# Softmax scores of the first block moved from chunk starts to chunk middles, behind values and turn

### What does this kernel compute?

```python
def sliding_window_attention(q, k, v, sinks):
    ...
    s = jnp.einsum('bnqhgd,bnkhd->bnhgqk', qb, kk).astype(jnp.float32) * (D ** -0.5)
    ...
    s = jnp.where(valid[None, :, None, None], s, -1e30)
    ...
    p = jax.nn.softmax(jnp.concatenate([s, sink], axis=-1), axis=-1)[..., :-1]
    o = jnp.einsum('bnhgqk,bnkhd->bnqhgd', p.astype(v.dtype), vv)
    return o.reshape(B, S, H * D)

def hybrid_layer(x, c_act, positions, ...):
    mod = c_act @ w_mod + b_mod
    ...
    proj = h @ w_in
    ...
    a_out = sliding_window_attention(aq, ak, av, sinks) * jax.nn.silu(ag)
    ...
    r_out = rms_norm(r).reshape(B, S, RET_W) * jax.nn.silu(rg)
    ...
    g_out = rms_norm(g, gla_norm_gain).reshape(B, S, GLA_W) * jax.nn.silu(gg)
    y = jnp.concatenate([a_out, r_out, g_out], axis=-1) @ w_out
    return x + gate * rms_norm(y, post_gain)
```

### What was edited?

The eight scores move from points 30, 32, ... 44 to 31, 33, ... 45. Turns (33 to 47) and values (35 to 48) keep theirs. Where they meet at one point, TensorE's order becomes values j-2, turn j-1, score j; before, it was turn, then values, with the score alone half a chunk earlier. ScalarE copies the turned half out ahead of the exponentials and of the head norm's roots. VectorE takes the denominator, the copy of the turned half, the maximum and then the head scales.

```diff
-SCORE_AT = [30 + 2 * j for j in range(8)]
+SCORE_AT = [31 + 2 * j for j in range(8)]
 TURN_AT = [33 + 2 * j for j in range(8)]
 VALUE_AT = [35 + 2 * j for j in range(7)] + [48]
...
+                if at in TURN_AT:
+                    transposed(it, TURN_AT.index(at))
                 if at in SCORE_AT:
                     exponentials(it, SCORE_AT.index(at))
                 if at in HEAD_SUM_AT:
                     head_root(it, HEAD_SUM_AT.index(at))
...
-                if at in TURN_AT:
-                    transposed(it, TURN_AT.index(at))
...
+                if at - 1 in SCORE_AT:
+                    denominator(it, SCORE_AT.index(at - 1))
+                if at in TURN_AT:
+                    transposed(it, TURN_AT.index(at))
+                if at in SCORE_AT:
+                    maximum(it, SCORE_AT.index(at))
                 if at in HEAD_SUM_AT[1::2]:
                     n = HEAD_SUM_AT.index(at)
                     head_scale(it, n - 1)
                     head_scale(it, n)
-                if at in SCORE_AT:
-                    maximum(it, SCORE_AT.index(at))
-                if at - 1 in SCORE_AT:
-                    denominator(it, SCORE_AT.index(at - 1))
-                if at in TURN_AT:
-                    transposed(it, TURN_AT.index(at))
...
+                if at in VALUE_AT:
+                    values(it, VALUE_AT.index(at))
+                if at in TURN_AT:
+                    turn_probs(it, TURN_AT.index(at))
                 if at in SCORE_AT:
                     score(it, SCORE_AT.index(at))
-                if at in TURN_AT:
-                    turn_probs(it, TURN_AT.index(at))
-                if at in VALUE_AT:
-                    values(it, VALUE_AT.index(at))
```

### What did one profiled run look like?

The page is one execution under the profiler, slowest core; times in us unless marked ns, Lnnn a source line. Parts: engine busy times, 40 slices in busy tenths (PEclk is TensorE's granted clock), DMA queues, the critical chain, the costliest instruction groups (busy, mean ns, idle before and its releaser), DMA issues.

```text
span 3985.4 us, 61376 instructions
## 1 busy us (share of the span) xinstructions
PE 3701.6 (93%) x22388; PEld 2990.2 (75%) x22388; DVE 2124.2 (53%) x3355; ACT 1725.2 (43%) x2899; POOL 1777.2 (45%) x1288
## 2 busy tenths in 40 slices
PE   4999999999997899888999999999899899999997
PEld 3867767777775777667888997887777778887886
DVE  5546546556456576667224654336567673245234
ACT  2355355354354454554224453335455552243233
POOL 1544435344343422335445885554322354455444
PEclk8999999999998999989999999999999999999998
DMA  6433434333423321112322453322221223222322
GB/s 252 132 122 127 145 118 137 126 137 132 140 103 106 110 69 54 59 54 90 100 95 91 154 173 100 95 95 81 94 69 54 68 81 95 93 92 95 95 95 100
DMA packets 127221, 421.32 MB, mean 106 GB/s; under 512 B 17280, under 2 KB 19104, under 8 KB 126368
## 3 DMA queue, kind: packets, MB, share of 16 engines
q1 hardware_dynamic: 121488, 410.09, 31.4%
q10 hardware_dynamic: 5520, 8.34, 0.6%
HBM read 397.40 MB, written 6.29 MB: 101 GB/s over the span
## 4 chain that ended last, share of the span: by engine, by line
PE 54%; DVE 7%; ACT 3%; issue 2%; POOL 0%; DMA 0%; SPq 0%; ACTq 0%; DVEq 0%; POOLq 0%
PE lin L2674 30%; PE lin L2683 15%; PE bankO L2799 2%; PE lin L2932 2%; PE bankT L2741 2%; DVE x L2319 1%; DVE tmp L2285 1%; DVE y L2318 1%; PE scores L2774 1%; DVE h_lo L2308 1%; DVE staged L2297 1%; ACT whi L1904 1%; PE lin L2816 1%; PE lin L2704 0%; PE scores L2775 0%
## 5 line engine op out<-in xcount | busy, mean ns | idle before, releaser
L1885 POOL TENSOR_TENSOR wlo<-late_raw,whi 128x512 fp32r<-128x512 f32 x456 | 642.5, 1432 | 766.6 <-PE lin L2683 498.6
L1885 POOL TENSOR_TENSOR wlo<-wraw,whi 128x512 fp32r<-128x512 f32 x452 | 636.3, 1431 | 713.3 <-PE lin L2683 497.8
L2674 PE MATMUL lin<-h_hi,whi 128*128 128x512 f32 (+1 forms) x1896 | 714.9, 384 | 48.9 <-ACT f L2198 12.6
L2674 PE MATMUL lin<-h_lo,whi 128*128 128x512 f32 (+1 forms) x1896 | 701.5, 377 | 0.0
L523 POOL TENSOR_TENSOR wlo<-wraw,whi 128x512 fp32r<-128x512 f32 x260 | 356.4, 1392 | 465.7 <-PE lin L1168 280.2
L2674 PE MATMUL lin<-a_hi,whi 128*128 128x512 f32 (+1 forms) x1280 | 472.1, 376 | 11.9 <-ACT tmp L2207 7.9
L2674 PE MATMUL lin<-a_lo,whi 128*128 128x512 f32 (+1 forms) x1280 | 469.3, 374 | 0.0
L2674 PEld LDWEIGHTS lin<-h_hi,whi 128*128 128x128 f32 x1896 | 368.5, 194 | 133.6 <-issue 24.7
L1904 ACT ACTIVATE whi<-late_raw 128x1024 fp32r<-128x1024 f32 x228 | 239.1, 1057 | 516.5 <-PE lin L2674 411.3
L1904 ACT ACTIVATE whi<-wraw 128x1024 fp32r<-128x1024 f32 x226 | 237.3, 1057 | 499.0 <-PE lin L2674 416.0
L2683 PE MATMUL lin<-h_hi,wlo 128*128 128x512 f32 (+1 forms) x1896 | 439.3, 375 | 1.2 <-POOL wlo L1885 0.7
(11 more groups left out here) (381 smaller groups left out, 6428.1 us busy)
## 6 DMA issues: line engine op xcount, KB each, us to landing
wraw<-in_w SPq DMA_DIRECT2D x332, 512.0 KB, 3.5
late_raw<-in_w SPq DMA_DIRECT2D x212, 512.0 KB, 3.5
mod_ring<-in_w_ada SPq DMA_DIRECT2D x96, 512.0 KB, 4.6
mod_ring<-in_w_mod SPq DMA_DIRECT2D x32, 512.0 KB, 4.7
tmp<-tmp SPq DMA_DIRECT2D x224, 64.0 KB, 2.0
first_ring<-in_w_mod SPq DMA_DIRECT2D x16, 512.0 KB, 16.5
wraw<-in_dft_tokens SPq DMA_DIRECT2D x16, 512.0 KB, 3.6
late_raw<-in_dft_tokens SPq DMA_DIRECT2D x16, 512.0 KB, 3.6
```

Of the source, the lines that this page charges most:

```text
L1885: last = nc.gpsimd.tensor_tensor(wlo[:, s, half], raw_chunk[r][:, half], whi[:, s, half].bitcast(F32), ALU.subtract)
L2674: last = nc.tensor.matmul(bank[s][:, 0:p.w], whi[:, s, k * P:(k + 1) * P], h[:, k, 0:p.w], start=(k == 0 and h is parts[0]), stop=False)
```

### How long did it take before?

| | |
|---|---|
| median of three runs | 3984.42 us (3980.23 to 3987.14) |
| profiled execution, span | 3985.4 us |
| mean granted TensorE clock | 0.974 |
| PE busy | 3701.6 us (93%) |
| DVE, ACT, POOL busy | 2124.2, 1725.2, 1777.2 us |
| normalising on POOL, one step | 1.89 us, x32 |

### What did the forecast say?

TensorE was taken to set the time. To the kernel before were added 34 us of head-norm waits and 3 us for the shorter way from score to turn, less 6 us given back: +31 us, 4015 us, range 3998 to 4032.

### Did it help?

Slower: a run takes 1.2% more time than it did.

The changed kernel takes 4030.20 us (median of four runs, 4023.97 to 4034.09), the kernel before 3982.32 us in the same comparison (3973.21 to 3987.14). The ratio is 1.0117, interval [1.0099, 1.0135]: 1.2% slower, about 47 us. The forecast was +31 us, 4015 us, in a range of 3998 to 4032 us. In later comparisons the kernel before had medians of 3985.95 and 3987.47 us, so kernels are compared by their ratios to it.

The account below looks back on a forecast made before the run.

Parts of the forecast that it names:

- Main cause: ScalarE, points 31 and 39: exponentials of scores 0 and 4 delay the second head logarithm; TensorE idles 2.4 to 5.1 us more.
- these eight waits: TensorE before the modulation products of chunks 16 and 20, four units: 4.45 and 3.05 us more each.
- turn 0: TensorE at the first turn, behind the wait for bankM: about 1 us more in each of four units.
- 34 us: Head-norm exception on TensorE, chunks 16 and 20 and turn 0 in four units: 4 x (3.05 + 4.45 + 1).
- The returned waits: TensorE gets back 2.9 us at the values' copy and about 3 us at the first head sums; 6 in the sum.
- the shorter way from score to turn: Most chunks: about a chunk (some 7 us) remains, and maximum, exponentials and normalising take about as long; 3 us charged in all.
- The rival that all eight steps pay for the shorter way: Raised for the follow-up runs, not in the prediction: all eight score-to-turn steps cost; ratio stays 1.011 to 1.013; no chance given.

### Why was the prediction right in its cause and too low in its sum?

**Main cause, as forecast.** The change put the exponentials of scores 0 and 4 ahead of the second logarithm of each head-norm pair on ScalarE. TensorE waits for that logarithm before it may write the modulation products of chunks 16 and 20 into bankM. These eight waits grew from 5.9 to 31.7 us. The roots and the head scales behind that logarithm in turn hold up the denominator on VectorE. With the logarithm ahead of the exponentials and the denominator ahead of the head scales, and every score, turn and value left where the change put them, the ratio to the kernel before fell from 1.0117 to 1.0038: two thirds of the loss.

**The size of the wait.** The forecast was 2.4 to 3.7 us more at chunk 20 and 3.8 to 5.1 at chunk 16. At chunk 20 it was 3.24 - 0.73 = 2.5 us in all four units. The low end held there, since the table for the exponentials was loaded at 558.95, ahead of the maximum's end, and cost nothing; the later load for the logarithm, 1.28 us between two operations, was on the path. At chunk 16 it was 4.7 us in the second unit and 3.7 in the other three: the forecast was worked out for the second unit, where a rotation waits for its DMA 1.1 us longer, and charged to all. The forecast summed these eight waits to 30 us; they grew by 25.8. The section "What ACT_TABLE_LOAD costs" of "ScalarE: Activation LUTs" in the Trainium skill names 1283 ns for the load, as here, and a drain of about 1380 ns besides; in this trace the exponentials' last operation starts at 563.29 and takes 0.21 us, the load starts at 563.52, and the logarithm at 564.81, so no such gap is seen, and the measurement decides.

**The step that failed: idle time was taken for the whole cost.** The sum put a wait of 5.5 us down as 5.5 us. Behind it the granted clock is 0.50 in the next 5 us, with 39 products done instead of 53, and behind the other seven waits it is 0.50 to 0.69 where the kernel before has 1.00. Over the first block TensorE was busy 18.3 us longer with the same instructions, beside 28.3 us more idle time (together 46.6 of the 47 us). With the waits filled by 120 products whose results nobody uses, the clock behind them stayed at 1.00, PE's busy time without the added work was within 1.8 us of the kernel before, and the stretch became 11.0 us shorter. The forecast had no term for the clock, and it was the largest one missing.

**Luck in the number.** The range held by 2 us. The forecast of 31 us of idle time was near the measured 28.3 only because its errors cancel: 4 us too much for these eight waits and 4 us for turn 0 that did not come, against about 5 us at the unit's end that it left out. Had its 34 us come in full, the kernel would have taken some 8 us more, about 4038 us, above the range.

**The wait at the turn.** The forecast put about 1 us per unit on turn 0, behind the bankM wait. The changed kernel shows 0.5 us in all at the turns. That is not because the probabilities were early: with the logarithm alone moved ahead, the turns waited 17.8 us, and the ratio only fell to 1.0089. With the modulation products moved behind the chunk's high products the turns waited 32.1 us, and the kernel took 4042.23 us, ratio 1.0147. The wait for bankM hid a second, through the roots, the head scales and the denominator.

**The returned waits.** Of the 6 us, 5.5 did come back: the wait of values 0 for the values' copy (2.9 us) and that of the second head sum (2.6 us) are gone. But nothing was charged for the unit's end. The exponentials of score 7 now run half a chunk later; behind them ScalarE has a table load, an evacuation, six silus and a high part in a row, and TensorE waits 2.3 us for values 7 and 11.4 instead of 9.0 us at the first output products. In three of the four units the granted clock behind these waits is 0.50 or 0.66, where it was 1.00. With four of the silus moved behind the first copies, on top of the two cures above, the waits at the output products fell from 12.7 to 8.3 us and the clock behind them was 1.00 again. The ratio went from 1.0038 to 1.0023 with intervals that overlap; the same move in the kernel before gave 1.0007, nothing that can be measured.

**The other steps.** The forecast charged 3 us for the shorter way from score to turn. In the changed kernel the turns wait 0.5 us, and the products that fold the modulation rows 17.9 us instead of 15.0, since the maximum now stands ahead of the rows' transpose on VectorE. The 3.4 us are near the 3 charged, but most of them lie at a place that the forecast did not name. What remains at 1.0023 I did not separate: in the profiled run it is 1.6 us of idle time and 6.3 us of longer busy time. The rival that all eight steps pay for the shorter way would have left the ratio at 1.011 to 1.013 in the kernel with both cures, and has fallen as the main cause.

### What carries over to other kernels?

A score moved later on TensorE moves its exponentials later in ScalarE's row: look at what stands behind them there that TensorE needs soon, above all a small operation that frees a shared bank. Follow the chain one more step before you cure the first wait, as a second can lie under it. Read a wait in every repetition before you multiply one by their number: here the unit that was read had the longest. When a change makes a TensorE that hardly waited stand still for several microseconds, charge the wait and the slow products behind it; here that was 18 us on 28.

### What did the runs show of the hardware?

- The granted clock fell to 0.50 ahead of the end of a wait of 5.5 us (0.90 on average from 514.00 to 519.78) and stayed there for the next 5 us. It was 0.50 to 0.69 in the 5 us behind each of the eight waits of 3.2 to 5.5 us. Waits of 0.7 us at the same places left it at 1.00 in the kernel before. Behind waits of 2.6 us at the unit's end it was 0.50, 0.66, 0.66 and 1.00, so the same wait doesn't always cost the same.
- Adding 120 products of 128x512 that nobody needs to a kernel bound by TensorE did not slow it down: ratio 1.0090 instead of 1.0117, intervals overlapping, the stretch 11.0 us shorter in the profiled runs.
- ScalarE loaded the exponentials' table ahead of its wait for the maximum (558.95 to 560.23, first exponential at 561.48), so this exchange was free, while that of the logarithm cost its 1.28 us.
